# Two expert layers: new places for the raw query blocks, and the next layer's first four blocks loaded into the low parts' slots

## Chip, cores and metric

The kernel runs on one core of a Trainium2 chip. The metric is the device time of one execution in microseconds; before the change it is 2744.03 us, the median of three runs (2741.81 to 2745.07).

## What is computed

The whole network has two blocks of two layers for 256 tokens of width 1024. The change touches the two expert layers (`peer_ffn`) of the second block and the gated layer (`ple_add`) that follows each of them:

```python
def peer_ffn(x, norm_g, q_w, sub_keys, u, v):
    h = rmsnorm(x, norm_g).reshape(T, D)
    q = (h @ q_w).reshape(T, PEER_HEADS, 2, PEER_HALF)
    s = jnp.einsum('thcd,ckd->thck', q, sub_keys)
    s1, i1 = lax.top_k(s[:, :, 0], PEER_TOPK)
    s2, i2 = lax.top_k(s[:, :, 1], PEER_TOPK)
    ...
    best_s, best_pos = lax.top_k(cand_s, PEER_TOPK)
    idx = jnp.take_along_axis(cand_i, best_pos, axis=-1)
    gate = jax.nn.softmax(best_s, axis=-1)
    a = jnp.einsum('nd,nhkd->nhk', hb, u[ib])
    w = gb * jax.nn.gelu(a, approximate=False)
    return jnp.einsum('nhk,nhkd->nd', w, v[ib])

def ple_add(x, p_i, norm_g, proj, gate_w):
    gate = jax.nn.sigmoid(rmsnorm(x, norm_g) @ gate_w)
    return x + (p_i @ proj) * gate
```

Each token picks 16 of 16384 experts for each of 8 heads, and reads a row of `u` and a row of `v` (1024 floats each) for every one of them.

## The kernel before

All dense weights come as one stream of blocks of 128 x 1024 floats (`stream`), in the order of their use. SP's queue loads them, mostly into the four slots of `ring`; ACT rounds each block into a slot of `ring_hi` (`make_hi`), POOL or DVE takes the rest into a slot of `ring_lo` (`make_lo`), and PE multiplies both parts. `used` counts the blocks that PE is through with, over the whole program. Every wait of SP stands in one list written out by hand, so a transfer that must wait holds up all that are behind it.

The 16 query blocks of an expert layer are used raw, without parts, and so may lie anywhere. `raw(b)` gives the place of a block and `raw_loaded(b)` its semaphore. Before, blocks 0 and 1 lie at the arena's start, 2 and 3 in the part of the scores that is written late, 4 to 7 in `ring`, 8 and 9 in the low half of `hT`, 10 and 11 in `w`, 12 to 15 in the four slots of `ring_hi`. The blocks behind them belong to the gated layer: two of `ple_proj` and eight of `ple_gate`. The first four (both `proj`, gate 0 and gate 1) are `NEXT_IN_RING`: each goes into a ring slot once PE is through with the query block that lay there (4 to 7).

The picks of a layer go in 16 units (two halves of the tokens by eight heads) of 16 picks. A pick is one indirect DMA of POOL (`gather`): 128 tokens' rows of 2048 floats, u and v side by side, into one of `HELD` = 11 slots in the arena. DVE multiplies u with h (`dots`, four picks to a group), ACT makes the weights and their diagonal matrices (`weights`), PE multiplies these with v (`values`) and counts each finished pick in `expert_free`; `gather` waits for that count before it fills a slot again. The indices of unit n + 1 are made on DVE between the third and the fourth group of unit n (`experts_of`), and POOL waits for them. In `peer` on PE, query blocks 0 to 3 come before the first unit; after them one query block stands ahead of the first and of the third group of a unit, so that block 4 precedes group 0 of unit 0, and block 5 precedes group 2:

```python
for n in range(UNITS):
    for group in range(len(groups_of(n))):
        m = query_beside(n, group)
        if m is not None:
            key_scores(m - 1)
            query(m)
        if m == SUBS - 1:
            key_scores(m)
        values(n, group)
```

Ahead of the first unit, PE ends the layer before (`ssm` or `swa`) with `peer_front` between its last products: among others `first_key_scores`, which needs the stage's own columns (the sub-keys), a small load that ACT issues. The lines that the diff touches are those of `raw`, `turns_before`, `wait_loaded` and `make_hi`, SP's list, `values`, `dots` and `gather`.

Of the kernel before, what the change touches and what calls it, by code (L numbers as in the profile page):

```python
# [133 lines left out]
FRONT = 4  # L134
PICKS = UNITS * TOPK
HELD = 11
HELD_AT = 8088
SPACE = 31808
QUERY = {AT[f"peer{l}_q"] + m: (l, m) for l in range(2) for m in range(SUBS)}
NEXT_IN_RING = {AT[f"peer{l}_q"] + SUBS + i: AT[f"peer{l}_q"] + SLOTS + i for l in range(2) for i in range(RING)}  # L140
OUTS = {AT["ssm_out"]: 0, AT["swa_out"]: 1}
HELD_BACK = {AT[f"ple{l}_gate"] + 4: PICKS * (l + 1) - 3 for l in range(2)}
LAST_GATES = {AT[f"ple{l}_gate"] + 4 + i: PICKS * (l + 1) - HELD + i for l in range(2) for i in range(4)}
# [14 lines left out]
def build_program(nc, stream, experts, x_in, pos_in, cols_in, rows_in, out):  # L158
    n_blocks = AT["end"]
    ctx = ExitStack()  # L160
    with ctx:
# [149 lines left out]
        def peer_regions():  # L311
            r = places(ARENA, ("own", (2 * KEYS,)), ("s", (TB, SUBS, KEYS)), ("s2", (2, KEYS)), ("sv", (2, TOPK)),
                       ("si", (2, TOPK)), ("cand", (256,)), ("cand2", (256,)), ("bs", (TOPK,)),
                       ("bp", (TOPK,)), ("pa", (2, TOPK)), ("pf", (2, TOPK)), ("eq", (2, TOPK, TOPK)),
                       ("pk", (2, TOPK)), ("at", (TOPK,)), ("idx", (2, TOPK)), ("e", (2, TOPK)), ("sum", (1,)),
                       ("rc", (1,)), ("gate", (2, TOPK)), ("a", (2, TOPK)), ("g", (2, TOPK)), ("w", (2, TOPK)),
                       limit=HELD_AT)
            r["held"], _ = region(HELD_AT, HELD, EXPERT)
            r["q0"] = r["cand"]
            r["diag"] = split(row[:, 1, :], 2 * GROUP, P)  # L320
            r["qT"] = pick[:, 0:2, :]
            return r
# [14 lines left out]
        low_of_h = plain("queries_in_h_lo", hT_at + 4 * KD * T, 2, BLK)  # L337
        h_for_queries = plain("h_for_queries", hT_at, KD, T)

        def raw(b):  # L340
            l, m = QUERY.get(b, (0, SLOTS))
            if m < 2:
                return region(0, 2, BLK)[0][:, m, :]
            if m < SLOTS:
                return peer_regions()["s"][:, m - 2, SUBS // 2:SUBS, :].rearrange("p m c -> p (m c)")
            if m < 2 * SLOTS:
                return ring[:, b % RING, :]
            if m < 2 * SLOTS + 2:
                return low_of_h[:, m - 2 * SLOTS, :]
            if m < 3 * SLOTS:  # L350
                return queries_in_w[:, m - 2 * SLOTS - 2, :]
            return queries_in_ring_hi[:, b % SLOTS, :]

        def turns_before(b):
            return b // RING - sum((b >= AT[f"peer{l}_q"] + SLOTS) + 2 * (b >= AT[f"peer{l}_q"] + SUBS) for l in range(2))

        def in_ring(b):
            return b not in QUERY or QUERY[b][1] // SLOTS == 1

        def raw_loaded(b):  # L360
            return loaded[b % RING] if in_ring(b) else of(f"queries_loaded{QUERY[b][1] // SLOTS}")

        def wait_loaded(e, b, i=None, per_turn=0):

            if not in_ring(b):
                e.wait_ge(raw_loaded(b), 16 * SLOTS * (QUERY[b][0] + 1))
                return
            v = 16 * (turns_before(b) + 1)
            e.wait_ge(loaded[b % RING], v if i is None else i * (16 * per_turn // RING) + v)
# [6 lines left out]

        def part(b):
            if b in LAST_GATES:
                hi_lo = rounded("gate_parts", HELD_AT + LAST_GATES[b] % HELD * EXPERT, 2, BLK)[0]
                return hi_lo[:, 0], hi_lo[:, 1]  # L380
            return ring_hi[:, b % SLOTS, :], ring_lo[:, b % SLOTS, :]

        def make_hi(act, b, i=None, per_turn=0):

            wait_loaded(act, b, i, per_turn)
            if b in NEXT_IN_RING:
                act.wait_ge(used, AT["ple0_proj" if b < AT["peer1_q"] else "ple1_proj"])
            elif b in LAST_GATES:
                act.wait_ge(of("expert_free"), LAST_GATES[b] + 1)
            elif b - SLOTS in LAST_GATES:  # L390
                act.wait_ge(used, b - 2 * SLOTS + 1)
# [122 lines left out]
        def _(sp):  # L514
# [6 lines left out]
            while b < n_blocks:  # L521

                if b in OUTS:
                    first_query = AT[f"peer{OUTS[b]}_q"]
                    if OUTS[b] == 0:
                        sp.wait_ge(used, AT["ssm_z"])
                    else:
                        sp.wait_ge(of("swa_kv"), 1)
                    for m in (0, 1, 2 * SLOTS + 2, 2 * SLOTS + 3):
                        sp.dma_start(raw(first_query + m), stream[first_query + m]).then_inc(raw_loaded(first_query + m), 16)  # L530
                if b in QUERY:
                    l, m = QUERY[b]
                    if m == 0:
                        sp.wait_ge(used, AT["swa_out" if l else "ssm_out"])
                        for early in (2 * SLOTS, 2 * SLOTS + 1):
                            sp.dma_start(raw(b + early), stream[b + early]).then_inc(raw_loaded(b + early), 16)
                        if l == 0:
                            sp.wait_ge(of("ssm_yT_d"), 2 * SG)
                        else:
                            sp.wait_ge(of("att_o"), HEADS)  # L540
                        for early in (2, 3):
                            sp.dma_start(raw(b + early), stream[b + early]).then_inc(raw_loaded(b + early), 16)
                    if m < SLOTS or m // SLOTS == 2:
                        b += 1
                        continue
                    if m < 2 * SLOTS:
                        who, own = SPLIT[b - 2 * SLOTS][1:]
                        sp.wait_ge(lo_ready[who], own + 1)
                    else:
                        sp.wait_ge(used, AT[f"peer{l}_q"] - SLOTS + m % SLOTS + 1)  # L550
                    sp.dma_start(raw(b), stream[b]).then_inc(raw_loaded(b), 16)
                    b += 1
                    continue
                if b in NEXT_IN_RING:
                    sp.wait_ge(used, NEXT_IN_RING[b] + 1)
                    sp.dma_start(raw(b), stream[b]).then_inc(raw_loaded(b), 16)
                    b += 1
                    continue
                way = SPLIT.get(b - RING, (0, "used"))[1]
                end = b  # L560
# [1 line left out]
                    end += 1  # L562
                if b in HELD_BACK:
                    pick_of = HELD_BACK[b]
                    sp.wait_ge(expert_landed[pick_of % HELD], 16 * (pick_of // HELD + 1))
                first = b - RING + 1 if way == "used" else SPLIT[b - RING][2] + 1
                free = used if way == "used" else lo_ready[way]
                turns = (end - b) // RING
# [19 lines left out]
        def _(pe):  # L588
# [662 lines left out]
            def peer(l):  # L1251
# [41 lines left out]
                def values(n, group):  # L1293
                    tb = n // PH
                    pe.wait_ge(of("peer_diag"), group_count(l, n, group) + 1)
                    for k in range(*groups_of(n)[group]):
                        first, end = n % PH == 0 and k == 0, n % PH == PH - 1 and k == TOPK - 1
                        v = R["held"][:, (PICKS * l + TOPK * n + k) % HELD, D:]
                        diag = R["diag"][:, k % (2 * GROUP), :]
                        lower = pe.matmul(ps[:, 2 * tb, :], diag, v[:, 0:HALF], start=first, stop=end)  # L1300
                        if tb == 1 and (first or end):
                            lower.then_inc(y_ready, 1)
                        pe.matmul(ps[:, 2 * tb + 1, :], diag, v[:, HALF:D], start=first, stop=end)\  # L1303
                          .then_inc(of("expert_free"), 1)
# [718 lines left out]
        def _(dve):  # L2023
# [654 lines left out]
            def peer(l):  # L2678
# [38 lines left out]
                def dots(n, group):  # L2717
                    h = bank(4 + 2 * (n // PH), 2)
                    for k in range(*groups_of(n)[group]):
                        g = PICKS * l + TOPK * n + k  # L2720
                        u = R["held"][:, g % HELD, 0:D]
                        dve.wait_ge(expert_landed[g % HELD], 16 * (g // HELD + 1))
                        last = dve.scalar_tensor_tensor(u, u, 1.0, h, ALU.mult, ALU.mult,  # L2723
                                                        accum_out=R["a"][:, n % 2, k:k + 1])
                    last.then_inc(of("peer_a"), 1)
# [84 lines left out]
        def _(pool):  # L2810
# [19 lines left out]
            def expert_rows(l, at):  # L2830
# [4 lines left out]
                def gather(n, ks):  # L2835
                    for k in ks:
                        g = PICKS * l + TOPK * n + k
                        if g >= HELD:
                            pool.wait_ge(of("expert_free"), g - HELD + 1)
                        pool.indirect_dma_start(R["held"][:, g % HELD, :], None, experts,  # L2840
                                                bass.IndirectOffsetOnAxis(ap=idx[:, n % 2, k:k + 1], axis=0))\
                            .then_inc(expert_landed[g % HELD], 16)

                pool.wait_ge(of("peer_idx0"), l + 1)
                pool.wait_ge(used, base)
# [181 lines left out]
```

## Time and profile before

| | us |
|---|---|
| median of three runs | 2744.03 |
| their range | 2741.81 to 2745.07 |
| the profiled execution's own time | 2741.04 |
| its span | 2739.2 |
| PE busy in the span | 2461.3 |
| DVE busy | 1915.0 |
| ACT busy | 1178.3 |
| POOL busy | 855.8 |

The span is the time from the first to the last instruction of the profiled execution; some 2 us of its own time lie around it. The profile has one page and a trace behind it. Busy shares are averages over stages of very different kinds, so the rows of a stage (a stretch of the span) are read, not the totals. POOL's busy time for a gather is the issue of the transfer alone; when its bytes move is seen in the counts of the DMA queues: q0 carries POOL's gathers, q1 what SP loads, q10 what ACT loads.

### The profile page before, as it was taken

How to read it: one execution, taken by the hardware profiler on the slowest of the kernel's cores; microseconds unless marked ns; L12 is line 12 of the kernel's file. 1: busy time of each engine (PE TensorE's matmuls, PEld its weight loads, DVE VectorE, ACT ScalarE, POOL GpSimd, SP SyncE). 2: the span in 40 equal slices, each digit the busy share in tenths (PEclk: the TensorE clock that was granted, in tenths of full speed). 3: DMA queues.
4: the chain of work that ended last, by engine and by line, in shares of the span. 5: the costliest groups of instructions: out<-in, count | busy, mean ns of one | idle time of the engine just before them, and what ended most of it. 6: DMA issues, size and time to landing. Idle time of an engine off the chain costs nothing.

```text
span 2739.2 us, 32208 instructions
## 1 busy us (share of the span) xinstructions
PE 2461.3 (90%) x10416; PEld 1678.3 (61%) x10416; DVE 1915.0 (70%) x3841; ACT 1178.3 (43%) x2586; POOL 855.8 (31%) x700
## 2 busy tenths in 40 slices
PE   8999999999989999998998787789988998777688
PEld 7888788888778877986544333334765454333244
DVE  7885588888768875654676767666667676776675
ACT  4446744444564456563333333333453333323334
POOL 0005400000230026754333333444433333333442
PEclk9999999999999999999999889999999999999999
DMA  6654365556425553448999999999639999999996
GB/s 209 189 180 139 117 198 190 172 192 190 158 70 195 188 163 127 165 142 331 420 418 421 417 419 415 414 414 420 205 142 413 420 421 421 417 420 417 411 414 265
DMA packets 142240, 783.39 MB, mean 286 GB/s; under 512 B 15904, under 2 KB 16416, under 8 KB 76576
## 3 DMA queue, kind: packets, MB, share of 16 engines
q0 software_dynamic: 73728, 536.90, 47.4%
q1 hardware_dynamic: 65648, 237.45, 26.1%
q10 hardware_dynamic: 2736, 7.46, 0.9%
q8 instruction: 66, 1.08, 0.2%
q14 instruction: 62, 0.51, 0.1%
HBM read 780.69 MB, written 1.05 MB: 285 GB/s over the span
## 4 chain that ended last, share of the span: by engine, by line
PE 48%; DMA 22%; issue 9%; DVE 8%; ACT 7%; POOL 6%; another core or an unknown queue 0%; POOLq 0%; ACTq 0%; SPq 0%; DVEq 0%
DMA arena<-experts,arena 22%; PE ps L717 11%; PE ps L1300 6%; PE ps L1303 6%; PE ps L718 6%; PE ps L695 5%; PE ps L696 5%; PE ps L697 5%; POOL ring_lo L401 4%; DVE arena L2723 2%; ACT row L1912 2%; POOL arena L2840 1%; PE ps L1258 1%; ACT arena L1905 1%; ACT L1903 1%
## 5 line engine op out<-in xcount | busy, mean ns | idle before, releaser
L2723 DVE SCALAR_TENSOR_TENSOR arena<-arena,ps 128x1024 f32<-128x1024 f32 x512 | 616.4, 1219 | 370.3 <-DMA arena<-experts,arena 354.0
L1300 PE MATMUL ps<-arena,row 128*128 128x512 f32 x1024 | 568.3, 638 | 197.3 <-ACT row L1912 190.3
L2840 POOL DMA_INDIRECT arena<-experts,arena x512 | 485.3, 948 | 761.4 <-PE ps L1303 508.9
L1303 PE MATMUL ps<-arena,row 128*128 128x512 f32 x1024 | 549.7, 620 | 0.0
L717 PE MATMUL ps<-hT,ring_hi 128*128 128x512 f32 x1408 | 503.4, 400 | 2.9 <-DVE hT L2239 2.7
L394 ACT ACTIVATE ring_hi<-ring 128x1024 fp32r<-128x1024 f32 x408 | 429.8, 1058 | 172.4 <-PE ps L697 127.4
L1300 PEld LDWEIGHTS ps<-arena,row 128*128 128x128 f32 x1024 | 198.2, 202 | 474.5 <-ACT row L1912 259.5
L401 POOL TENSOR_TENSOR ring_lo<-ring,ring_hi 128x1024 fp32r<-128x1024 f32 x139 | 334.5, 2416 | 235.0 <-ACT ring_hi L394 212.7
L718 PE MATMUL ps<-hT,ring_lo 128*128 128x256 f32 x1408 | 395.9, 281 | 0.0
L1303 PEld LDWEIGHTS ps<-arena,row 128*128 128x128 f32 x1024 | 205.5, 201 | 266.4 <-issue 266.4
L401 DVE TENSOR_TENSOR ring_lo<-ring,ring_hi 128x1024 fp32r<-128x1024 f32 x269 | 324.1, 1228 | 18.3 <-ACT ring_hi L394 17.6
L717 PEld LDWEIGHTS ps<-hT,ring_hi 128*128 128x128 f32 x1408 | 265.3, 188 | 69.7 <-issue 3.1
L2817 POOL TENSOR_TENSOR rs<-ms,cols 128x1 f32<-128x1 f32 (+1 forms) x41 | 26.4, 645 | 842.2 <-DVE ms L2053 733.1
L718 PEld LDWEIGHTS ps<-hT,ring_lo 128*128 128x128 f32 x1408 | 266.7, 189 | 2.8
L1903 ACT ACTIVATE arena<-arena 128x4 f32<-128x4 f32 (+1 forms) x138 | 28.4, 206 | 533.2 <-DVE arena L2723 513.3
L1912 ACT ACTIVATE row<-cols,arena 128x128 f32<-128x128 f32 x512 | 164.6, 390 | 4.5
L695 PE MATMUL ps<-ring_hi,w 128*128 128x512 f32 x352 | 138.3, 393 | 3.0 <-DVE ring_lo L401 3.0
L1542 ACT ACTIVATE arena<-arena 128x256 f32<-128x256 f32 x88 | 36.9, 419 | 235.7 <-DVE arena L2280 235.7
L696 PE MATMUL ps<-ring_lo,w 128*128 128x512 f32 x352 | 137.9, 392 | 0.0
L697 PE MATMUL ps<-ring_hi,w 128*128 128x512 f32 x352 | 137.0, 389 | 0.0
L695 PE MATMUL ps<-hT,ring_hi 128*128 128x256 f32 (+1 forms) x392 | 114.1, 291 | 4.3 <-POOL ring_lo L401 2.4
L1905 ACT ACTIVATE arena<-arena 128x1 f32<-128x1 f32 x512 | 110.2, 284 | 4.5
(350 smaller groups left out, 3599.4 us busy)
## 6 DMA issues: line engine op xcount, KB each, us to landing
ring<-stream SPq DMA_DIRECT2D x424, 512.0 KB
arena<-experts,arena POOLq DMA_INDIRECT x512
row<-rows_in ACTq DMA_DIRECT2D x11, 512.0 KB, 5.2
arena<-stream SPq DMA_DIRECT2D x8, 512.0 KB, 5.8
queries_in_ring_hi<-stream SPq DMA_DIRECT2D x8, 512.0 KB
queries_in_w<-stream SPq DMA_DIRECT2D x4, 512.0 KB, 7.8
queries_in_h_lo<-stream SPq DMA_DIRECT2D x4, 512.0 KB, 5.3
x<-x_in SPq DMA_DIRECT2D x1, 1024.0 KB, 5.3
```

The source lines that it names most:

```text
L394: act.activation(part(b)[0], raw(b), ACT.Copy).then_inc(hi_ready, 1)
L401: e.tensor_tensor(lo, raw(b), hi.bitcast(F32), ALU.subtract).then_inc(lo_ready[who], 1)
L695: pe.matmul(dst, a[0], b[0], start=start, stop=False)
L696: pe.matmul(dst, a[0], b[1], start=False, stop=False)
L697: return pe.matmul(dst, a[1], b[0], start=False, stop=stop)
L717: pe.matmul(ps[:, bank_at, :], hi, hT[:, :, k, :], start=k == 0, stop=False)
L718: last = pe.matmul(ps[:, bank_at, 0:T], lo, hT_hi[:, k, :], start=False, stop=k == KD - 1)
L1300: lower = pe.matmul(ps[:, 2 * tb, :], diag, v[:, 0:HALF], start=first, stop=end)
L1303: pe.matmul(ps[:, 2 * tb + 1, :], diag, v[:, HALF:D], start=first, stop=end)\
L1912: last = act.activation(R["diag"][:, k % (2 * GROUP), :], col("ident"), ACT.Copy, scale=R["w"][:, n % 2, k:k + 1])
L2723: last = dve.scalar_tensor_tensor(u, u, 1.0, h, ALU.mult, ALU.mult, accum_out=R["a"][:, n % 2, k:k + 1])
L2840: pool.indirect_dma_start(R["held"][:, g % HELD, :], None, experts, bass.IndirectOffsetOnAxis(ap=idx[:, n % 2, k:k + 1], axis=0))\
```

## The change

It gives the raw query blocks other places: 2 and 3 in the eleventh slot of the picks, 4 and 5 in `w`, 6 and 7 in the late part of the scores, 8 and 9 in the low half of `hT` as before, 10 to 13 in `ring`, 14 at the arena's end, 15 in `ring_hi`. The first four blocks of the gated layer (`AHEAD`) go raw into the slots of `ring_lo`, where their low parts are written later in place. SP loads them as soon as PE is through with the last blocks of the layer before. Gate blocks 2 and 3 follow in the ring slots of query blocks 12 and 13. The slots of the picks are counted from each layer's own start (`slot_of`, `landings`). In `gather`, the pick with k = 10 of a layer's first unit waits until four query blocks are used (blocks 2 and 3 lie in its slot), and the pick with k = 11 until six are; with `IN_ARENA` = `HELD` = 11 the second branch of `held` (a slot in `w`) is taken by no pick.

```diff
 HELD = 11
+IN_ARENA = 11
...
-NEXT_IN_RING = {AT[f"peer{l}_q"] + SUBS + i: AT[f"peer{l}_q"] + SLOTS + i for l in range(2) for i in range(RING)}
+QUERIES_IN_RING = (12, 13, 10, 11)
+QUERIES_LOADED = ((0, 1, 4, 5), (8, 9, 2, 3, 6, 7, 14))
+AHEAD = {AT[f"peer{l}_q"] + SUBS + i: l for l in range(2) for i in range(SLOTS)}
...
         def raw(b):
-            l, m = QUERY.get(b, (0, SLOTS))
+            l, m = QUERY.get(b, (0, SUBS))
+            if b in AHEAD:
+                return blocks_in_ring_lo[:, b % SLOTS, :]
+            if m in QUERIES_IN_RING or m == SUBS:
+                return ring[:, b % RING, :]
             if m < 2:
                 return region(0, 2, BLK)[0][:, m, :]
...
+            if m < 4:
+                return split(peer_regions()["held"][:, IN_ARENA - 1, :], 2, BLK)[:, m - 2, :]
+            if m < 6:
+                return queries_in_w[:, m - 4, :]
+            if m < 8:
+                return peer_regions()["s"][:, m - 6, SUBS // 2:SUBS, :].rearrange("p m c -> p (m c)")
+            if m < 10:
+                return low_of_h[:, m - 8, :]
+            return region(SPACE - BLK, BLK)[0] if m == 14 else queries_in_ring_hi[:, b % SLOTS, :]
...
+        def slot_of(g):
+            return g % PICKS % HELD
...
         def make_hi(act, b, i=None, per_turn=0):
...
-            if b in NEXT_IN_RING:
+            if b in AHEAD:
                 act.wait_ge(used, AT["ple0_proj" if b < AT["peer1_q"] else "ple1_proj"])
...
+                    sp.wait_ge(used, AT["swa_out" if l else "ssm_out"])
+                    load(8, 10)
+                    if l == 0:
+                        sp.wait_ge(of("ssm_yT_d"), 2 * SG)
+                    else:
+                        sp.wait_ge(of("att_o"), HEADS)
+                    load(2, 4)
+                    load(6, 8)
+                    load(14, 15)
+                    for n, m in enumerate(QUERIES_IN_RING):
+                        who, own = SPLIT[b - SLOTS + n][1:]
                         sp.wait_ge(lo_ready[who], own + 1)
+                        load(m, m + 1)
+                    for n in range(SLOTS):
+                        sp.wait_ge(used, b - SLOTS + n + 1)
+                        load(SUBS + n, SUBS + n + 1)
+                    load(SUBS - 1, SUBS)
+                    for n in range(2):
+                        sp.wait_ge(used, b + QUERIES_IN_RING[n] + 1)
+                        load(SUBS + SLOTS + n, SUBS + SLOTS + n + 1)
...
                         if g >= HELD:
-                            pool.wait_ge(of("expert_free"), g - HELD + 1)
-                        pool.indirect_dma_start(R["held"][:, g % HELD, :], None, experts,
+                            pool.wait_ge(of("expert_free"), max(g - HELD + 1, PICKS * l))
+                        if n == 0 and k == IN_ARENA - 1:
+                            pool.wait_ge(used, base + 4)
+                        if n == 0 and k == IN_ARENA:
+                            pool.wait_ge(used, base + 6)
+                        pool.indirect_dma_start(held(g), None, experts,
                                                 bass.IndirectOffsetOnAxis(ap=idx[:, n % 2, k:k + 1], axis=0))\
-                            .then_inc(expert_landed[g % HELD], 16)
+                            .then_inc(expert_landed[slot_of(g)], 16)
```

POOL's queue at the start of the first expert layer, before the change: the first row is pick 0, `peer_idx` comes with the indices of picks 8 to 15 and then of the next unit, `expert_free` is PE's count of finished picks, and `blocks_used` is `used`.

```order
L2840 DMA arena<-experts,arena 128x2048 [waits blocks_used,peer_idx0]
L2840 DMA arena<-experts,arena 128x2048 x7
L2817 TENSOR_TENSOR rs<-ms,cols 128x1 [waits ms_ready]
L2840 DMA arena<-experts,arena 128x2048 [waits peer_idx]
L2840 DMA arena<-experts,arena 128x2048 x2
L2840 DMA arena<-experts,arena 128x2048 [waits expert_free] x5
L2840 DMA arena<-experts,arena 128x2048 [waits expert_free,peer_idx]
```

The same place with the change:

```order
L2873 DMA arena<-experts,arena 128x2048 [waits blocks_used,peer_idx0]
L2873 DMA arena<-experts,arena 128x2048 x7
L2846 TENSOR_TENSOR rs<-ms,cols 128x1 [waits ms_ready]
L2873 DMA arena<-experts,arena 128x2048 [waits peer_idx]
L2873 DMA arena<-experts,arena 128x2048
L2873 DMA arena<-experts,arena 128x2048 [waits blocks_used]
L2873 DMA arena<-experts,arena 128x2048 [waits blocks_used,expert_free]
L2873 DMA arena<-experts,arena 128x2048 [waits expert_free] x4
L2873 DMA arena<-experts,arena 128x2048 [waits expert_free,peer_idx]
```

The eleventh and the twelfth pick have got a wait for `blocks_used` of their own; nothing has changed place.

SP's queue from the query blocks of the first expert layer to the first gate block that is held back, before the change (`ssm_yT_d` and `block_lo_by_pool` come with the end of the layer before, `expert_landed0` with the third pick from the end):

```order
L536 DMA queries_in_h_lo<-stream 128x1024 [waits blocks_used]
L536 DMA queries_in_h_lo<-stream 128x1024
L542 DMA arena<-stream 128x1024 [waits ssm_yT_d]
L542 DMA arena<-stream 128x1024
L551 DMA ring<-stream 128x1024 [waits block_lo_by_pool] x4
L551 DMA queries_in_ring_hi<-stream 128x1024 [waits blocks_used] x4
L556 DMA ring<-stream 128x1024 [waits blocks_used] x4
L579 DMA ring<-stream 128x1024 [waits block_lo_by_pool] x2
L579 DMA ring<-stream 128x1024 [waits block_lo_by_pool,expert_landed0]
```

And with the change:

```order
L564 DMA queries_in_h_lo<-stream 128x1024 [waits blocks_used]
L564 DMA queries_in_h_lo<-stream 128x1024
L564 DMA arena<-stream 128x1024 [waits ssm_yT_d]
L564 DMA arena<-stream 128x1024 x4
L564 DMA ring<-stream 128x1024 [waits block_lo_by_pool] x4
L564 DMA blocks_in_ring_lo<-stream 128x1024 [waits blocks_used] x4
L564 DMA queries_in_ring_hi<-stream 128x1024
L564 DMA ring<-stream 128x1024 [waits blocks_used] x2
L608 DMA ring<-stream 128x1024 [waits block_lo_by_pool,expert_landed0]
```

Three loads have come in ahead of the four ring loads, and five instead of four stand behind them; of the six ring loads that came one by one later, two are left.

## Rows read from the trace of the kernel before

**Rows 1.** The page's 40 slices of 68.5 us: busy share in tenths, DMA.

```profile
DMA  6654365556425553448999999999639999999996
```

**Rows 2.** Busy time by stretch: us, PE, PEld, DVE, ACT, POOL busy (instructions), PEclk, DMA, GB/s.

```profile
1268.00:1888.00 620.00, 520.98 (x1298) 250.28 (x1298) 430.62 (x1072) 208.84 (x654) 245.32 (x252) 0.93 1.01 418
2052.00:2680.00 628.00, 522.53 (x1320) 252.16 (x1319) 437.28 (x1081) 211.57 (x665) 252.28 (x258) 0.95 1.01 417
```

**Rows 3.** The page's DMA queues (packets, MB, share) and issues (times, KB each).

```profile
q0 software_dynamic: 73728, 536.90, 47.4%
ring<-stream SPq DMA_DIRECT2D x424, 512.0 KB
```

**Rows 4.** Timeline, POOL, 1279 to 1307 us: start, length, instruction, [idle before, releaser].

```profile
1279.27 0.94 POOL L2840 DMA_INDIRECT arena<-experts,arena  x1 [0.30 <-issue]
...
1294.18 0.94 POOL L2840 DMA_INDIRECT arena<-experts,arena  x1 [13.96 <-PE ps L1303]
...
1306.46 0.94 POOL L2840 DMA_INDIRECT arena<-experts,arena  x1 [4.48 <-DVE arena L2190]
```

**Rows 5.** Timeline, PE, 1277 to 1310 us.

```profile
1277.80 8.51 PE L1258 MATMUL ps<-h_for_queries,arena 128*128 128x256 f32 x32
...
1291.92 1.12 PE L1300 MATMUL ps<-arena,row 128*128 128x512 f32 x2 [0.98 <-ACT row L1912]
...
1306.20 3.62 PE L1258 MATMUL ps<-h_for_queries,ring 128*128 128x256 f32 x16
```

**Rows 6.** DMA queues: packets of q0 from 1260 to 1297 us.

```profile
q0 software_dynamic: 1579, 11.54, 75.0%
```

**Rows 7.** Timeline, POOL, 2049 to 2080 us.

```profile
2049.93 1.02 POOL L2840 DMA_INDIRECT arena<-experts,arena  x1 [4.83 <-DVE arena L2190]
...
2079.31 0.94 POOL L2840 DMA_INDIRECT arena<-experts,arena  x1 [14.96 <-PE ps L1303]
```

**Rows 8.** Timeline, PE, 2045 to 2095 us.

```profile
2045.17 0.68 PE L653 MATMUL ps<-arena,pick 128*128 128x128 f32 x4
...
2091.34 3.62 PE L1258 MATMUL ps<-h_for_queries,ring 128*128 128x256 f32 x16
```

**Rows 9.** DMA queues: packets of q0 from 2045 to 2081, then to 2082 us.

```profile
q0 software_dynamic: 1571, 11.48, 76.4%
q0 software_dynamic: 1596, 11.64, 76.1%
```

**Rows 10.** DMA queues: packets of q0 from 2052 to 2053 us.

```profile
q0 software_dynamic: 8, 0.07, 15.4%
```

**Rows 11.** Timeline, SP's DMA queue, 1242 to 1351 us.

```profile
1242.52 1.74 SPq L542 DMA_DIRECT2D arena<-stream  x2
...
1259.88 3.18 SPq L551 DMA_DIRECT2D queries_in_ring_hi<-stream  x4
1290.97 59.88 SPq L556 DMA_DIRECT2D ring<-stream  x4
```

**Rows 12.** Busy time by stretch, 1256 to 1260 us.

```profile
1256.00:1260.00 4.00, 4.00 (x21) 3.40 (x20) 0.75 (x2) 1.28 (x3) 0.00 (x0) 1.00 0.00 0
```

**Rows 13.** Timeline, SP's DMA queue, 2033 to 2134 us.

```profile
2033.74 0.81 SPq L542 DMA_DIRECT2D arena<-stream  x2
...
2076.11 57.52 SPq L556 DMA_DIRECT2D ring<-stream  x4
```

**Rows 14.** Timeline, ACT's DMA queue, the next stage's own columns.

```profile
2037.73 0.33 ACTq L1486 DMA_DIRECT2D arena<-cols_in  x1
```

**Rows 15.** DMA issues, 2037 to 2046 us: times, KB each, us from issue to landing.

```profile
arena<-cols_in ACTq DMA_DIRECT2D x1, 128.0 KB, 6.5
```

**Rows 16.** Timeline, DVE, the twelfth pick of the first layer.

```profile
1301.99 1.22 DVE L2723 SCALAR_TENSOR_TENSOR arena<-arena,ps 128x1024 f32<-128x1024 f32 x1
```

**Rows 17.** Timeline, PE, values after a pause in the second layer.

```profile
2145.27 2.07 PE L1300 MATMUL ps<-arena,row 128*128 128x512 f32 x2 [4.09 <-ACT row L1912]
```

**Rows 18.** Busy time by stretch, 2145 to 2149 us.

```profile
2145.00:2149.00 4.00, 3.73 (x5) 1.65 (x6) 1.51 (x4) 1.72 (x3) 0.00 (x0) 0.50 1.02 424
```

More of the change, by code:

```diff
@@ L317, in peer_regions @@
                        limit=HELD_AT)
-            r["held"], _ = region(HELD_AT, HELD, EXPERT)
+            r["held"], _ = region(HELD_AT, IN_ARENA, EXPERT)
             r["q0"] = r["cand"]
@@ L338, in build_program @@
         h_for_queries = plain("h_for_queries", hT_at, KD, T)
+        blocks_in_ring_lo = plain("blocks_in_ring_lo", ring_lo_at, SLOTS, BLK)
         def raw(b):
-            l, m = QUERY.get(b, (0, SLOTS))
+            l, m = QUERY.get(b, (0, SUBS))
[3 more added lines that the diff above has]
+                return ring[:, b % RING, :]
             if m < 2:
                 return region(0, 2, BLK)[0][:, m, :]
-            if m < SLOTS:
-                return peer_regions()["s"][:, m - 2, SUBS // 2:SUBS, :].rearrange("p m c -> p (m c)")
@@ L346, in raw @@
[L346 to L352, printed above, removed]
-        def turns_before(b):
-            return b // RING - sum((b >= AT[f"peer{l}_q"] + SLOTS) + 2 * (b >= AT[f"peer{l}_q"] + SUBS) for l in range(2))
-        def in_ring(b):
-            return b not in QUERY or QUERY[b][1] // SLOTS == 1
@@ L360, in raw_loaded @@
-        def raw_loaded(b):
-            return loaded[b % RING] if in_ring(b) else of(f"queries_loaded{QUERY[b][1] // SLOTS}")
+            if m < 4:
[6 more added lines that the diff above has]
+                return low_of_h[:, m - 8, :]
@@ new lines, in raw, with in_ring, loaded_with @@
+            return region(SPACE - BLK, BLK)[0] if m == 14 else queries_in_ring_hi[:, b % SLOTS, :]
+        def in_ring(b):
+            return b not in AHEAD and (b not in QUERY or QUERY[b][1] in QUERIES_IN_RING)
+        def turns_before(b):
+            return sum(in_ring(earlier) for earlier in range(b % RING, b, RING))
+        def loaded_with(b):
+            m = QUERY[b][1] if b in QUERY else SUBS
+            for n, blocks in enumerate(QUERIES_LOADED):
+                if m in blocks:
+                    return n, len(blocks)
+            return len(QUERIES_LOADED), 1 + SLOTS
@@ new lines, in raw_loaded, with held, landings @@
+        def raw_loaded(b):
+            return loaded[b % RING] if in_ring(b) else of(f"queries_loaded{loaded_with(b)[0]}")
+        def slot_of(g):
+            return g % PICKS % HELD
+        def held(g):
+            if slot_of(g) < IN_ARENA:
+                return peer_regions()["held"][:, slot_of(g), :]
+            return queries_in_w.rearrange("p m c -> p (m c)")
+        def landings(g):
+            return 16 * (g // PICKS * len(range(slot_of(g), PICKS, HELD)) + g % PICKS // HELD + 1)
@@ L363, in wait_loaded @@
         def wait_loaded(e, b, i=None, per_turn=0):
             if not in_ring(b):
-                e.wait_ge(raw_loaded(b), 16 * SLOTS * (QUERY[b][0] + 1))
+                l = QUERY[b][0] if b in QUERY else AHEAD[b]
+                e.wait_ge(raw_loaded(b), 16 * loaded_with(b)[1] * (l + 1))
                 return
@@ L378, in part @@
             if b in LAST_GATES:
-                hi_lo = rounded("gate_parts", HELD_AT + LAST_GATES[b] % HELD * EXPERT, 2, BLK)[0]
+                hi_lo = rounded("gate_parts", HELD_AT + slot_of(LAST_GATES[b]) * EXPERT, 2, BLK)[0]
                 return hi_lo[:, 0], hi_lo[:, 1]
@@ L528, in _ @@
                         sp.wait_ge(of("swa_kv"), 1)
-                    for m in (0, 1, 2 * SLOTS + 2, 2 * SLOTS + 3):
+                    for m in QUERIES_LOADED[0]:
                         sp.dma_start(raw(first_query + m), stream[first_query + m]).then_inc(raw_loaded(first_query + m), 16)
                 if b in QUERY:
[L532 to L547, printed above, removed]
-                        sp.wait_ge(lo_ready[who], own + 1)
[L549 to L557, printed above, removed]
+                    l = QUERY[b][0]
+                    def load(first, end, base=b):
+                        for m in range(first, end):
+                            sp.dma_start(raw(base + m), stream[base + m]).then_inc(raw_loaded(base + m), 16)
+                    sp.wait_ge(used, AT["swa_out" if l else "ssm_out"])
@@ L558, in _ @@
+                    for n in range(SLOTS):
[5 more added lines that the diff above has]
+                        load(SUBS + SLOTS + n, SUBS + SLOTS + n + 1)
+                    b += SUBS + SLOTS + 2
                     continue
@@ L564, in _ @@
                     pick_of = HELD_BACK[b]
-                    sp.wait_ge(expert_landed[pick_of % HELD], 16 * (pick_of // HELD + 1))
+                    sp.wait_ge(expert_landed[slot_of(pick_of)], landings(pick_of))
                 first = b - RING + 1 if way == "used" else SPLIT[b - RING][2] + 1
@@ L1297, in values @@
                         first, end = n % PH == 0 and k == 0, n % PH == PH - 1 and k == TOPK - 1
-                        v = R["held"][:, (PICKS * l + TOPK * n + k) % HELD, D:]
+                        v = held(PICKS * l + TOPK * n + k)[:, D:]
                         diag = R["diag"][:, k % (2 * GROUP), :]
@@ L2720, in dots @@
                         g = PICKS * l + TOPK * n + k
-                        u = R["held"][:, g % HELD, 0:D]
-                        dve.wait_ge(expert_landed[g % HELD], 16 * (g // HELD + 1))
+                        u = held(g)[:, 0:D]
+                        dve.wait_ge(expert_landed[slot_of(g)], landings(g))
                         last = dve.scalar_tensor_tensor(u, u, 1.0, h, ALU.mult, ALU.mult,
```

## Prediction

> **What bounds the kernel now.** I read the 40 slices first, then busy time by stretch, and then the two places where a gather starts. In the slices the DMA share is 9 in two long runs that hold the two expert layers [rows 1]. Over 620 and 628 us of these layers the DMA engines are busy all the time (share 1.01) at 418 and 417 GB/s, while PE is busy for 521 and 523 us, DVE for 431 and 437 [rows 2]. So while experts are gathered, bytes set the time: a byte moved out of the gather is worth 1 / 418 us per KB, and a time without transfers in it is lost whole, since nothing behind it runs faster to catch up. The 512 picks carry 536.9 MB in 73728 packets, which is 1.049 MB, 144 packets and 2.51 us for one; a block of 512 KB is 0.524 MB and 1.25 us [rows 2, 3].
>
> **Where the gather is thinnest.** There are eleven slots, so POOL issues eleven picks and then waits. In the first layer the eleventh is issued at 1279.27, and the twelfth waits 13.96 us for PE's first finished pick and goes at 1294.18 [rows 4]. What the engines have left at that point decides: q0 has moved 1579 packets by 1297 us, at some 57 a us (144 / 2.51), so the eleventh pick's last packet (11 x 144 = 1584) passes at 1297.1 [rows 6]. The twelfth came 2.9 us ahead of that, and no time is lost. In the second layer the twelfth is issued at 2079.31 [rows 7], and packet 1584 passes between 2081 and 2082, at 2081.5 [rows 9]. These two joints are where the change puts its waits.
>
> **The wait for six query blocks.** This is the largest term. The change lets the twelfth pick go only when PE is through with query block 5. That block stands on PE behind the values of groups 0 and 1 (eight picks) and ahead of group 2. In the trace the values begin at 1291.92, and block 5 runs from 1306.20 for 3.62 us, to 1309.8 [rows 5]; the second layer's runs from 2091.34 to 2095.0 [rows 8]. PE works without a pause from the first value to there, and needs only the first eight picks for it, so the change does not bring it forward. No other transfer is waiting: SP's next load needs query block 12, four units later. So the engines run dry from 1297.1 on.
>
> How soon bytes flow after the issue, no row shows for an engine without other work. Below, it is the 0.94 us of the issue [rows 4]; above, 2.9 us, from the first pick of the second layer, issued at 2049.93 [rows 7], whose first 8 packets fall between 2052 and 2053 [rows 10], but behind SP's blocks. I take 2.0, the middle, because that row had a queue ahead of it. The first layer then restarts at 1309.9 + 2.0 = 1311.9, 14.8 us after the eleventh pick's end; the second at 2095.1 + 2.0 = 2097.1, 15.6 us after. The Trainium skill (DMA: Bandwidth & Descriptors, Specifications) gives about 1 us to the first byte for a transfer issued from GpSimd; by that figure the two dry times would be 1 us shorter each, an estimate that leaves the sign alone.
>
> **The wait for four query blocks** on the eleventh pick moves it from 1279.27 to the end of query block 3, at 1277.80 + 8.51 = 1286.3 [rows 4, 5]. At that point some four picks (10 us) are still to move, so I cost it at nothing; the cover is the ten picks ahead, and it would have to shrink by 6 us to show.
>
> **The early loads.** Before, proj 0 and 1, gate 0 and 1 are loaded in the gather: SP's four ring loads run from 1290.97 for 59.88 us and from 2076.11 for 57.52 us [rows 11, 13]. They go. The first of each four was nearly through before the eleventh pick's end; the three behind it came after, and are 3 x 1.25 = 3.8 us of transfer saved behind the joint, in each layer. The first block's saving lies ahead of the joint and is swallowed by the dry time. So are the costs there: query block 15 as a fifth load after 1259.88 (1.25 us), and any delay of the first picks, up to the 15 us at which the joint would see it, as long as PE is not held up. Gate 2 and 3 are loaded in the gather in both kernels, earlier now, at the same bytes: nothing.
>
> **Three more loads ahead of the ring.** SP issues five instead of two at 1242.52 and 2033.74 [rows 11, 13]. In the first layer 3.8 us more of transfer go into a time in which the engines stand still, 1256 to 1260 us, share 0.00 [rows 12]: nothing. In the second the next stage's own columns are issued on ACT's queue at 2037.73, while SP's blocks move, and land 6.5 us later, at 2044.2 [rows 14, 15]. PE reads them at 2045.17 [rows 8], 0.9 us on. If they must queue behind three more blocks they land up to 3.8 us later, and PE, and with it query block 5, is late by 2.8 us; if the queues share, by nothing. SP does not get all its blocks out ahead of 2037.73, so I take 1.5.
>
> **The rest.** Reading raw blocks from other places, the lows written in place, the slots counted anew in the second layer and the wait for 256 finished picks there change no instruction's size and wait for what is long done: nothing.
>
> **Sum.** First layer 14.8 - 3.8 = 11.0; second 15.6 - 3.8 + 1.5 = 13.3; together 24.3 us. The profiled execution took 2741.04 us, 3 us below the median of the runs shown; it becomes 2765.3, and the median 2744.03 becomes 2768.
>
> **Rivals.**
> - *Faster.* The wait for six blocks costs nothing because the eleven picks in flight cover it, and only the early loads count: 3.8 us in the first layer and 3.8 less 1.5 in the second, 6.1 together, 2738. It decides at one point: block 5 would have to end by 1295.1, 2 us ahead of the eleventh pick's last packet. It starts at 1306.20. 4%.
> - *A second dry time.* The twelfth pick's product on DVE (before, at 1301.99 [rows 16]) is what the indices of unit 1 wait for; POOL issued pick 16 at 1306.46, 4.5 us on [rows 4]. With the change the twelfth pick is through at 1314.4 and its product starts up to 2.3 us later (before, its packets ended near 1297.1 + 144 / 57 + 0.1 = 1299.7), so pick 16 goes at 1321.2 and its bytes flow at 1323.2 to 1324.1, while the five picks ahead last until 1311.9 + 5 x 2.51 = 1324.4. The margin is under about 1 us. Beyond it PE adds: it stands still for some 10 us, and where it stood still for 4.09 us before, a pair of its products took 2.07 us [rows 17] against 1.12 [rows 5], at a granted clock of 0.50, 1.2 of 2.4 GHz [rows 18]. That delays freed slots, against some 5 us of picks in hand. The price is 1 to 4 us in each layer, 2770 to 2776. 10%. The Trainium skill (TensorE: Matmul & The Clock Gate, Part 1) states that an idle engine falls to half clock and recovers when busy; by that rule a pause on PE costs more than its length, and the trace agrees; the picks in hand hide it.
> - *Given back.* The gather is not really set by bytes, and the pause is caught up later: 2744, give or take 5. Share 1.01 over 620 us speaks against it. 4%.
>
> **How the numbers follow.** The forecast has 82%. Its bounds: the first byte after 1 or 2.9 us instead of 2.0 is -2 or +2 for both layers; the own columns are -1.5 or +1.3; the median of three runs moves by 2. So 2768 with 2761 to 2774 for itself. The second dry time lifts the upper end to 2776, and a shorter joint (POOL's bytes at once, the columns at no cost, a low median) the lower to 2760. What a measurement of this kernel can tell from no change is about 0.2%, 5.5 us. Faster has the first rival, 4%, no change the third, 4%, slower the rest, 92%.
>
> **What would show it.** In the changed profile POOL's twelfth pick of each layer ends its wait on PE's query product, not on a value, 15 us later than before; the DMA share falls to 0 for some 12 to 16 us right there, and is 1.0 from then on; DVE's product of the twelfth pick waits for a transfer; PE is idle for some 10 us ahead of group 2; no ring load lies between 1290 and 1351. A DMA share that stays at 1.0 at the joint would prove the sum wrong, and so would a gap with an unchanged end of the gather. If the end of the second layer's own columns stays ahead of PE's need, 1.5 us of the sum go.

## The result, and the profile after

The changed kernel takes 2768.39 us, the median of four runs (2766.18 to 2771.18), against 2744.28 for four runs of the kernel before: a ratio of 1.009, 95% interval 1.0072 to 1.0107, 24.1 us slower. The profiled execution took 2766.18 us with a span of 2764.4, 25.2 more than before.

Of the page's 40 slices, the DMA line:

```profile
DMA  6554455555425544447999999999457999999996
```

The second run of 9s now begins with a 7: a slice of 69.1 us that holds the joint of the second layer (the place at which the eleven picks in flight run out). The slice of the kernel before that holds this joint was full [rows 1]. Busy time by stretch, from behind the joint to near the end of each layer's gather (us, PE, PEld, DVE, ACT, POOL busy, PEclk, DMA share, GB/s):

```profile
1312.00:1884.00 572.00, 471.94 (x1131) 219.67 (x1132) 394.89 (x975) 190.26 (x599) 224.14 (x232) 0.93 1.01 418
2110.00:2680.00 570.00, 474.86 (x1125) 220.24 (x1126) 393.11 (x970) 190.08 (x597) 224.40 (x232) 0.92 1.01 418
```

Behind the joints nothing has changed: share 1.01 at 418 GB/s, as in [rows 2]. The gather did not catch up. POOL's timeline around the joints (start, length, instruction, idle before and its releaser), the eleventh, twelfth and seventeenth pick of each layer:

```profile
1285.20 0.94 POOL L2873 DMA_INDIRECT arena<-experts,arena  x1 [7.64 <-PE ps L1287]
1309.22 0.94 POOL L2873 DMA_INDIRECT arena<-experts,arena  x1 [23.08 <-PE ps L1287]
...
1319.22 0.93 POOL L2873 DMA_INDIRECT arena<-experts,arena  x1 [4.11 <-DVE arena L2219]
...
2083.68 0.94 POOL L2873 DMA_INDIRECT arena<-experts,arena  x1 [10.87 <-PE ps L1287]
2107.20 0.94 POOL L2873 DMA_INDIRECT arena<-experts,arena  x1 [22.58 <-PE ps L1287]
...
2117.37 0.93 POOL L2873 DMA_INDIRECT arena<-experts,arena  x1 [4.28 <-DVE arena L2219]
```

Before, PE's first finished value (L1303) released the twelfth pick, after POOL had waited 13.96 and 14.96 us [rows 4, 7]. Now L1287, the query product, releases it, after 23.08 and 22.58 us; the eleventh pick itself goes later too, after a wait for the query product of 7.64 and 10.87 us. PE's timeline at the same places (query block 5, the next group's first value, and, at 2054.87, the product that reads the stage's own columns):

```profile
1304.83 3.62 PE L1287 MATMUL ps<-h_for_queries,queries_in_w 128*128 128x256 f32 x16
1318.47 2.08 PE L1329 MATMUL ps<-arena,row 128*128 128x512 f32 x2 [10.03 <-ACT row L1941]
...
2054.87 0.68 PE L682 MATMUL ps<-arena,pick 128*128 128x128 f32 x4
...
2102.80 3.62 PE L1287 MATMUL ps<-h_for_queries,queries_in_w 128*128 128x256 f32 x16
2116.62 2.08 PE L1329 MATMUL ps<-arena,row 128*128 128x512 f32 x2 [10.19 <-ACT row L1941]
```

Block 5 ends at 1308.5 and 2106.4, and only then do bytes flow again. Busy time in stretches of 2 us across the two joints:

```profile
1294.00:1296.00 2.00, 2.00 (x6) 0.95 (x5) 1.93 (x8) 1.56 (x7) 0.00 (x0) 1.00 0.82 340
1296.00:1298.00 2.00, 2.00 (x6) 0.81 (x5) 1.90 (x6) 0.78 (x3) 0.00 (x0) 1.00 0.05 20
1298.00:1300.00 2.00, 2.00 (x6) 0.90 (x5) 2.00 (x5) 0.00 (x0) 0.00 (x0) 1.00 0.00 0
...
1308.00:1310.00 2.00, 0.44 (x3) 0.04 (x1) 0.00 (x0) 0.00 (x0) 0.78 (x1) 1.00 0.00 0
1310.00:1312.00 2.00, 0.00 (x0) 0.00 (x0) 0.00 (x0) 0.00 (x0) 1.39 (x3) 1.00 0.54 102
1312.00:1314.00 2.00, 0.00 (x0) 0.00 (x0) 0.00 (x0) 0.00 (x0) 1.57 (x2) 0.92 1.01 426
...
2092.00:2094.00 2.00, 2.00 (x6) 0.95 (x5) 1.93 (x8) 1.59 (x7) 0.00 (x0) 1.00 0.23 82
2094.00:2096.00 2.00, 2.00 (x6) 0.84 (x5) 1.90 (x6) 0.75 (x3) 0.00 (x0) 1.00 0.00 0
...
2106.00:2108.00 2.00, 0.42 (x2) 0.02 (x1) 0.00 (x0) 0.00 (x0) 0.80 (x1) 1.00 0.00 0
2108.00:2110.00 2.00, 0.00 (x0) 0.00 (x0) 0.00 (x0) 0.00 (x0) 1.39 (x3) 0.75 0.62 119
2110.00:2112.00 2.00, 0.00 (x0) 0.00 (x0) 0.00 (x0) 0.00 (x0) 1.55 (x2) 0.50 0.96 401
```

The share falls between 1294 and 1298 and between 2092 and 2094, stays at 0.00 through all the stretches left out, and is back at 1312 and 2110. Two microseconds times what each stretch lacks of a share of 1 makes 15.3 us in the first layer and 16.5 in the second (over the whole neighbourhood of each joint, 1284 to 1316 and 2070 to 2116). With 2 x 3.75 us of block transfers saved behind the joints that is 31.8 - 7.5 = 24.3 us, of the 25.2 by which the span grew; the 0.9 left over are within the spread of the runs.

That the layers themselves carry it is seen from the last pick of each, before and after:

```profile
1906.92 0.94 POOL L2840 DMA_INDIRECT arena<-experts,arena  x1 [2.16 <-PE ps L1303]
2691.16 0.94 POOL L2840 DMA_INDIRECT arena<-experts,arena  x1 [2.16 <-PE ps L1303]
...
1916.40 0.94 POOL L2873 DMA_INDIRECT arena<-experts,arena  x1 [2.16 <-PE ps L1332]
2715.29 0.94 POOL L2873 DMA_INDIRECT arena<-experts,arena  x1 [2.61 <-PE ps L1332]
```

From the first pick (1265.41 and 2049.93 before, 1264.03 and 2059.64 after) to the last, the first layer took 641.5 us and takes 652.4, the second 641.2 and 655.7: 10.9 and 14.4 us more, 25.3 together. All that lies outside the two layers changed by 0.1 us in sum. Dry time less saved loads gives 11.5 and 12.8 us. The layers fit within 1 and 2 us, with opposite sign, so part of the closer fit of the total is chance. How the restart looks from the queue, packets of q0 from 1310, 1311 and 1312 us, each for 1 us:

```profile
q0 software_dynamic: 7, 0.06, 33.2%
q0 software_dynamic: 18, 0.15, 75.0%
q0 software_dynamic: 53, 0.43, 102.8%
```

The twelfth pick is issued at 1309.22; its first packets come between 1310 and 1311 and the full rate of 53 a us from 1312 on. From the issue to an even flow the idle engines cost about 2.3 us: 2.8 us from 1309.22 to 1312, less 0.4 for the 25 packets that had already come (at 57 a us).

SP's timeline in the first layer:

```profile
1241.12 2.62 SPq L564 DMA_DIRECT2D arena<-stream  x5
...
1258.49 3.19 SPq L564 DMA_DIRECT2D blocks_in_ring_lo<-stream  x4
1261.72 0.47 SPq L564 DMA_DIRECT2D queries_in_ring_hi<-stream  x1
1462.91 19.20 SPq L564 DMA_DIRECT2D ring<-stream  x2
```

The four blocks that ran from 1290.97 to 1350.85 before [rows 11] are issued at 1258.49, ahead of the gather; the two later ring loads wait for query blocks 12 and 13.

### The profile page after: what moved, and what is told of

Its sections match the earlier page's. It is cut to its first block, busy times and chain, and to the rows that moved or that the text cites. A ratio compares the mean times of both kernels' runs of the same rounds, so it can differ in the third digit from the quotient of the medians.

```text
span 2764.4 us, 32211 instructions
## 1 busy us (share of the span) xinstructions
PE 2470.1 (89%) x10416; PEld 1681.4 (61%) x10416; DVE 1914.9 (69%) x3841; ACT 1177.4 (43%) x2586; POOL 854.5 (31%) x700
## 4 chain that ended last, share of the span: by engine, by line
PE 50%; DMA 20%; issue 10%; DVE 7%; ACT 7%; POOL 5%; another core or an unknown queue 0%; POOLq 0%; ACTq 0%; SPq 0%; DVEq 0%
DMA arena<-experts,arena 20%; PE ps L746 11%; PE ps L1329 7%; PE ps L1332 6%; PE ps L747 5%; PE ps L724 5%; PE ps L725 5%; PE ps L726 5%; POOL ring_lo L429 4%; DVE arena L2752 2%; PE ps L1287 2%; ACT row L1941 2%; ACT arena L1934 1%; POOL arena L2873 1%; ACT L1932 1%
## 5 line engine op out<-in xcount | busy, mean ns | idle before, releaser
L1332 PE MATMUL ps<-arena,row 128*128 128x512 f32 x1024 | 552.8, 623 | 0.0
L422 ACT ACTIVATE ring_hi<-ring 128x1024 fp32r<-128x1024 f32 x400 | 421.2, 1059 | 172.0 <-PE ps L726 126.0
L429 POOL TENSOR_TENSOR ring_lo<-ring,ring_hi 128x1024 fp32r<-128x1024 f32 x131 | 315.5, 2420 | 233.8 <-ACT ring_hi L422 211.7
L1332 PEld LDWEIGHTS ps<-arena,row 128*128 128x128 f32 x1024 | 207.6, 203 | 270.8 <-issue 270.8
```

The costliest lines, as they stand in the source:

```text
L429: e.tensor_tensor(lo, raw(b), hi.bitcast(F32), ALU.subtract).then_inc(lo_ready[who], 1)
```

## Experiments

Each was compared with the kernel before on the same chip. "Dry" is the time without transfers at the two joints in the profiled run, counted as above.

**Without the wait for six.** The twelfth pick's slot is one of the eleven in the arena, not the place of blocks 4 and 5, so the wait guards nothing there.

```diff
                         if n == 0 and k == IN_ARENA - 1:
                             pool.wait_ge(used, base + 4)
-                        if n == 0 and k == IN_ARENA:
-                            pool.wait_ge(used, base + 6)
```

> The changed kernel without the twelfth pick's wait for six query blocks; its slot is one of the eleven in the arena, so the wait for a freed slot remains. My theory: the DMA engines no longer run dry at the joint of either layer, and only the early loads are left, 3.8 us of transfer less behind the joint in the first layer and 2.3 to 3.8 in the second: 2737 to 2740 us, ratio to the kernel before 0.9975 to 0.9985, DMA share 1.0 at the joint, twelfth pick issued about 15 us after the first pick of that group's values begins as before (some 28 us after the layer's first pick). Rival: the loss comes from the early loads or the new places themselves (late first picks, PE held up): then the time stays near 2768 or falls by less than half, to 2756 or more.

Measured: 2737.84 us, ratio 0.9975 (0.9966 to 0.9984). POOL's eleventh and twelfth picks in this run:

```profile
1282.84 0.94 POOL L2871 DMA_INDIRECT arena<-experts,arena  x1 [4.42 <-PE ps L1287]
1290.44 0.94 POOL L2871 DMA_INDIRECT arena<-experts,arena  x1 [6.66 <-PE ps L1332]
...
2067.90 0.94 POOL L2871 DMA_INDIRECT arena<-experts,arena  x1 [8.40 <-PE ps L1287]
2074.99 0.94 POOL L2871 DMA_INDIRECT arena<-experts,arena  x1 [6.16 <-PE ps L1332]
```

The twelfth goes 7.6 and 7.1 us after the eleventh, released by the first value again (L1332), and the engines are dry for 0.1 us at each joint. So the early loads by themselves are worth 0.25%, 6.9 us. By these ratios this version is faster than both kernels.

**The wait alone, on the kernel before.**

```diff
                         if g >= HELD:
                             pool.wait_ge(of("expert_free"), g - HELD + 1)
+                        if n == 0 and k == HELD:
+                            pool.wait_ge(used, base + 6)
```

> The kernel before with nothing but the wait for six query blocks on the twelfth pick of each layer. My theory: the whole dry time without the early loads' gain, so more than the changed kernel loses: 14.8 + 15.6 = 30 us over the kernel before, plus up to 2 us for the restart, 2772 to 2778 us, ratio 1.010 to 1.0125; DMA share 0 for 12 to 15 us at each joint. If PE's later query block 5 in the second layer comes from the early loads, it is back at 45.0 us after the layer's first pick here; if not, it is at 47.5 as with the change. Rival: the loss belongs to the loads: time within 5 us of 2744.

Measured: 2773.80 us, ratio 1.0111 (1.0096 to 1.0126). The twelfth pick of each layer:

```profile
1306.88 0.94 POOL L2842 DMA_INDIRECT arena<-experts,arena  x1 [26.05 <-PE ps L1258]
...
2106.17 0.94 POOL L2842 DMA_INDIRECT arena<-experts,arena  x1 [31.24 <-PE ps L1258]
```

The wait is the whole loss: +1.11% here and -0.25% for the early loads make +0.86%, and both together were measured at 0.90% (0.72 to 1.07). The dry time is 9.8 and 14.8 us; 12 to 15 at each joint were expected, and the first joint missed that, since block 5 began only 36.46 us after that layer's first pick (1302.48 less 1266.02) instead of 40.79 as before.

In the second layer block 5 begins 41.28 us after the first pick, at 2101.78 against 2060.50. The two distances of the expectation do not match: 45.0 was the one of the kernel before, taken to block 5's end, and 47.5 the one of the changed kernel, taken to the issue behind it. From start to start they are 41.41 and 43.16. The test would then put the difference down to the early loads, but the other runs do not: with early loads it is 40.69 and 42.40 us (without the wait, and waiting for five, below), without them 42.44 and 42.32 (the wait for four alone, and the loads late again). It scatters from run to run, and the loads do not set it.

**Block 5 one group earlier.** In the first unit only, the order of PE (and of ACT, which uses the same function) is changed; the wait for six stays.

```diff
         def query_beside(n, group):
 
+            if n == 0:
+                return FRONT + group if group < 2 else None
             m = FRONT + (len(EVEN) * n + group) // 2
             return m if group % 2 == 0 and m < SUBS else None
```

> The changed kernel, but in the first unit PE works on query block 5 ahead of group 1 instead of group 2; the wait for six stays. My theory: the wait ends four picks of values (4 x 1.72 = 6.9 us) earlier in each layer, the dry time shrinks by that much, and the time falls by 13 to 14 us, to 2753 to 2756, ratio 1.003 to 1.0045. Rival that the dry time is not what is lost (the gather catches up, or another wait sets the end): no change from 2768.

Measured: 2751.61 us, ratio 1.0029 (1.0018 to 1.0041).

```profile
1295.94 0.94 POOL L2875 DMA_INDIRECT arena<-experts,arena  x1 [17.77 <-PE ps L1289]
...
2087.32 0.94 POOL L2875 DMA_INDIRECT arena<-experts,arena  x1 [15.72 <-PE ps L1289]
```

The waits shrink to 17.77 and 15.72 us and the dry time to 4.0 and 8.2 us. The loss follows the size of the pause: this kernel takes 16.8 us less than the changed one, where 13 to 14 were expected, and its time is 1.4 us below the expected range. In the first layer block 5 came 11.3 us earlier than in the profiled run above instead of 6.9, since PE's first value also came 4.5 us earlier in this run.

**The wait for four alone, on the kernel before.**

```diff
+                        if n == 0 and k == HELD - 1:
+                            pool.wait_ge(used, base + 4)
```

> The kernel before with nothing but the wait for four query blocks on the eleventh pick of each layer. My theory: the eleventh pick goes about 7 us later, while some four picks are still to move, so nothing is lost: within 3 us of the kernel before, ratio 0.999 to 1.001, DMA share 1.0 throughout. Rival that this wait also costs: each layer loses up to 7 us, 2758.

Measured: 2743.45 us, ratio 0.9996 (0.9986 to 1.0005), dry 0.1 and 0.8 us.

```profile
1283.26 0.94 POOL L2842 DMA_INDIRECT arena<-experts,arena  x1 [2.99 <-PE ps L1258]
1290.86 0.94 POOL L2842 DMA_INDIRECT arena<-experts,arena  x1 [6.67 <-PE ps L1303]
```

The eleventh pick waits 2.99 us for the query product in the first layer (9.65 in the second), and the twelfth is still released by the first value. The wait costs nothing that these runs can tell from zero, as the prediction had it.

**The early blocks loaded late again,** without the wait for six and with the new places kept.

```diff
+                    sp.wait_ge(used, b)
+                    load(SUBS - 1, SUBS)
                     for n in range(SLOTS):
-                        sp.wait_ge(used, b - SLOTS + n + 1)
+                        sp.wait_ge(used, b + SLOTS + n + 1)
                         load(SUBS + n, SUBS + n + 1)
-                    load(SUBS - 1, SUBS)
...
-                        if n == 0 and k == IN_ARENA:
-                            pool.wait_ge(used, base + 6)
```

> The changed kernel without the wait for six, and with its four early blocks loaded one by one after query blocks 4 to 7 are used, as before the change; the new places of the query blocks stay. My theory: the whole gain of the run without that wait is the early loads' bytes, so it goes: 2742 to 2747 us, ratio to the kernel before 0.999 to 1.0005, DMA share 1.0 at both joints. Rival: the gain comes from the new places or the other order of SP's loads: it stays, 2737 to 2740.

Measured: 2739.85 us against 2740.91 for the kernel before, ratio 0.9997 (0.9988 to 1.0006). The ratio is the expected one; the times of both kernels lay 4 us lower in this comparison. The gain is gone, while the next kernel, on the same chip and with the loads early, has 0.9974. So it came from the time of the four loads and not from the new places.

**Waiting for five blocks instead of six.**

```diff
                         if n == 0 and k == IN_ARENA:
-                            pool.wait_ge(used, base + 6)
+                            pool.wait_ge(used, base + 5)
```

> The changed kernel with the twelfth pick waiting for five query blocks instead of six. My theory: which block it is decides, not that there is a wait: block 4 ends ahead of the first values, some 3 us ahead of the first freed slot, so the wait costs nothing and the time is that of the run without it: 2737 to 2740 us, ratio 0.9968 to 0.9985. Rival that any wait on this count at that place costs: 2760 or more.

Measured: 2733.38 us against 2740.91, ratio 0.9974 (0.9962 to 0.9985). The twelfth pick of the first layer is released by the first value (L1332) again:

```profile
1293.95 0.94 POOL L2873 DMA_INDIRECT arena<-experts,arena  x1 [6.67 <-PE ps L1332]
```

A wait at the same place for the block before costs nothing. It is block 5's place, behind eight picks of values, that costs.

| kernel | dry, first + second layer | loads saved | sum | span less 2739.2 |
|---|---|---|---|---|
| changed | 15.3 + 16.5 | -7.5 | 24.3 | 25.2 |
| without the wait | 0.1 + 0.1 | -7.5 | -7.3 | -6.9 |
| wait alone | 9.8 + 14.8 | 0 | 24.6 | 27.3 |
| block 5 earlier | 4.0 + 8.2 | -7.5 | 4.7 | 4.5 |
| wait for four alone | 0.1 + 0.8 | 0 | 0.9 | 4.5 |
| loads late again | 0.0 + 0.7 | 0 | 0.7 | -1.1 |
| waiting for five | 0.1 + 0.3 | -7.5 | -7.1 | -7.9 |

All in us, from one profiled execution each, and the last two from a chip on which the kernel before was 3 to 4 us faster. The sum explains the spans within 1 us in four of the seven, and misses by 1.8 to 3.6 in the wait alone, the wait for four alone and the loads late again. The kernel before itself ranged over 8 us in 23 runs (2739.88 to 2748.13), so the closest fits are in part chance. Of the 2.7 us that the wait alone leaves open, 1.8 lie outside the layers: from first to last pick they took 10.3 and 15.2 us more than before.

## Why the prediction held, and where it did not

**The bound.** That bytes set the time of the gather, and that a pause in them is lost whole, is shown: the share behind the joints is 1.01 with and without the pause, and a shorter pause gave a shorter time in proportion.

**The wait for six.** Its mechanism and size are as forecast: 15.3 and 16.5 us dry against 14.8 and 15.6. The 2.0 us taken for the restart measured 2.3, and from block 5's end to the issue, where 0.1 was allowed, 0.8 passed (1308.45 to 1309.22, and 2106.42 to 2107.20). The Trainium skill (DMA: Bandwidth & Descriptors, Specifications) gives about 1 us to the first byte of such a transfer; here the first packets came 0.8 to 1.8 us after the issue, so the figure fits, but an even flow took longer.

**The wait for four, the fifth load, the new places.** Costed at nothing, and nothing was measured beyond the noise: 0.9996 (0.9986 to 1.0005) for the first, 0.9997 (0.9988 to 1.0006) for the new places and the wait for four with late loads. The fifth load had no run of its own. Without the wait for six no dry time swallows it, but none swallows the first early block's saving either, and both are one block, 1.25 us, so the price of the early loads stays at 7.5 us; that is argued, not shown.

**The early loads.** 3.8 us in each layer, 7.5 together, were forecast; 6.9 us, with an interval of 4 to 9, were measured.

**The own columns.** This step of the sum failed. The prediction took 1.5 us for a late start of PE in the second layer, because three more blocks move ahead of the small load on ACT's queue. The load was indeed slower. Its issue on ACT's queue, from the timeline, and its row among the DMA issues, 7.1 us to landing where it was 6.5 [rows 15]:

```profile
2047.43 0.34 ACTq L1515 DMA_DIRECT2D arena<-cols_in  x1
```

```profile
arena<-cols_in ACTq DMA_DIRECT2D x1, 128.0 KB, 7.1
```

It landed at 2054.5, and PE used it at 2054.87, 7.44 us after the issue, exactly as before (2045.17 less 2037.73 [rows 8, 14]). The margin of 0.9 us shrank to 0.3, and PE lost nothing. What stood in its place was 1.8 us in PE's own timing: block 5 began 43.16 us after the second layer's first pick instead of 41.41. The early loads do not explain that: over the seven runs with this order on PE the distance lay between 40.69 and 43.16, with them and without. The prediction treated the end of block 5 as fixed, and it is not. That two misses of about the same size and opposite sign left the sum where it was is luck.

**The rivals.** *Faster* is what the changed kernel does without the wait, 6.9 us, near its price of 6.1. *Given back* is ruled out by the share. *A second dry time* did not come: pick 16 is issued 10.0 us after the twelfth in the first layer (1319.22 less 1309.22), where 11.3 was allowed for, and the DMA share stays at 1 from 1312 on. Its other half did occur: after 10.03 and 10.19 us of idle time PE's first pairs of values took 2.08 us instead of 1.12, at a granted clock that had fallen to 0.50, 1.2 GHz, by 2110 in the second layer. The Trainium skill (TensorE: Matmul & The Clock Gate, Part 1) states that an idle engine falls to half clock; the trace agrees. The picks still to move hid what it cost: the share behind both joints is 1.01.

## What to carry to other kernels

Where transfers are the bound, find the place at which the fewest of them are in flight, and price every new wait there by what the engines still have to move: 2 to 3 us of cover stood against a wait of 15. A wait on a count of used blocks is a wait for everything that the counting engine does ahead of that block, here eight picks of matrix products; one count less was free. Bytes moved ahead of a saturated stretch were worth about their transfer time here (7.5 us by the sum, 4 to 9 measured), and this gain can be taken without the wait: 0.25% faster than before.

## What the runs showed of the hardware

At the start of each expert layer ACT stops between two small copies of a query product, for a time that no engine's work in the profile explains, and that differs from run to run. ACT's timeline of the changed kernel:

```profile
1268.97 0.28 ACT L1903 ACTIVATE pick<-ps 128x128 f32<-128x128 f32 x1 [1.22 <-PE ps L1287]
1275.52 0.28 ACT L1903 ACTIVATE pick<-ps 128x128 f32<-128x128 f32 x1 [6.27 <-remote]
```

and of the kernel with the wait alone:

```profile
1270.93 0.28 ACT L1874 ACTIVATE pick<-ps 128x128 f32<-128x128 f32 x1 [1.18 <-PE ps L1258]
1274.56 0.28 ACT L1874 ACTIVATE pick<-ps 128x128 f32<-128x128 f32 x1 [3.35 <-remote]
```

PE's product that it copies was done before in both, at 1270.95 and 1272.96, so 4.6 and 1.6 us ahead of the second copy; the profile puts the release down to "remote", not to an engine of this core. Over all profiled runs the stop lay between 3.35 and 8.16 us, apart from the first layer of the run with block 5 earlier, where the second copy waited for PE alone.

In the first layer block 5 follows this stop. Of the seven runs with the same order on PE:

| run | ACT's stop | block 5 begins after the first pick |
|---|---|---|
| wait alone | 3.35 | 36.46 |
| wait for four alone | 3.45 | 36.72 |
| loads late again | 4.67 | 37.66 |
| without the wait for six | 4.70 | 37.57 |
| before | 6.05 | 40.79 |
| changed | 6.27 | 40.80 |
| waiting for five | 6.30 | 40.81 |

So the stop is the likeliest source of the scatter in the first joint's dry times, 9.8 us with the wait alone against 15.3 in the changed kernel. In the second layer (stops of 6.30 to 7.44 us, block 5 at 40.69 to 43.16) no such order is seen.

What ends the stop stays open. In the first layer of these seven runs one packet of an instruction queue moves during it, here between 1270 and 1271 us in the changed kernel:

```profile
q8 instruction: 1, 0.02, 6.7%
```

That ACT waits for its own code behind the full DMA queues would fit the first layer. It does not fit the second: there the changed kernel has its longest stop, 7.44 us up to 2072.55, and no packet of an instruction queue moves between 2059 and 2073 us. No run tried it.
